# Five token tiles turned during the last convolution, and attention scores from split queries and keys

### Which function is being tuned?

```python
def first_block(x, ...):
    h = modulate(rms_norm(x, g_pre_mix), ...)
    uf, z, xs, B, C, dt = mixer_inputs(h, w_in, conv_w, conv_b, ...)  # 1792 channels convolved, then silu
    y, _, _ = ssd_bidir(xs, B, C, dt, ...)                            # state scan in both directions
    ...

def mla_mixer(x, cos, sin, w_in, q_norm, w_uq, kv_norm, w_ukv, w_o):
    ...
    q = (c_q @ w_uq).reshape(B, S, N_HEADS, 64 + 32)                  # 32 of them rotated
    kv = (c_kv @ w_ukv).reshape(B, S, N_HEADS, 64 + 64)
    for qs in range(0, S, 128):
        s = (q_nope @ k_nope + q_rope @ k_rope) * scale               # per head, keys up to qe
        p = softmax(where(causal, s, -inf))
        outs.append(p @ v[:, :qe])
    return concatenate(outs) @ w_o
```

### What was edited?

The last convolution is followed, inside `projections`, by the turning of token tiles 0 to 4, evicted by ScalarE alone; `ssd` turns only the other five and no longer mixes turning with the context states and the first decays. In `attention` queries and keys are kept as a high part (rounded to the type float32r) and a low part (the difference), and a score is the sum of three float32r products. There is one set of these tiles for two heads. The items of a pair go head by head, so that the head whose tile is refilled first has just been finished: keys are made after item 11, the first query tile after item 12, the second one after item 0 of the next pair, with the second head's keys kept in a spare tile until then.

```diff
@@ projections, TensorE
+                for s in range(2):
+                    pe.wait_ge(silud[s], NCTX + 1)
+                    pe.wait_ge(padded[s], NCV // 2 + 1)
+                for t in range(TURNED_EARLY):
+                    if t >= 2:
+                        pe.wait_ge(early_ev, t - 1)
+                    for f in range(10):
+                        last = pe.transpose(ps[3 * (t % 2) + f // 4][:, (f % 4) * P:(f % 4 + 1) * P], XF[:, f, t * P:(t + 1) * P], ident)
+                    last.then_inc(early_tr, 1)
@@ projections, ScalarE
+                for t in range(TURNED_EARLY):
+                    act.wait_ge(early_tr, t + 1)
+                    for b in range(3):
+                        w = 512 if b < 2 else 256
+                        last = act.activation(K.TOK[:, t, b * 512:b * 512 + w], ps[3 * (t % 2) + b][:, 0:w], ACT.Copy)
+                    last.then_inc(early_ev, 1)
                 silu(0, NCV // 2 - 1, 1, False)
...
+TURNED_EARLY = 5
...
-    turns = [NT + c for c in range(NTC)] + list(range(NT))
+    turns = [NT + c for c in range(NTC)] + list(range(TURNED_EARLY, NT))
+    NTURN = len(turns)
@@ ssd, TensorE (ScalarE and VectorE alike)
-                for n in range(NTC + 2):
-                    to_tokens(n)
-                to_tokens(NTC + 2)
-                context_state(0)
-                to_tokens(NTC + 3)
-                to_tokens(NTC + 4)
-                context_state(1)
-                for n in range(NTC + 5, NTT):
-                    to_tokens(n)
+                for n in range(NTURN):
+                    to_tokens(n)
+                for d in range(2):
+                    context_state(d)
@@ ssd, ScalarE, decays
-                        if u == NUC and h % 2 == 1:
-                            to_tokens(NTC + 2 + h // 2)
...
@@ attention
-PAIR_ITEMS = [(g, t, w) for g in (1, 0) for t in (4 * g + 3, 4 * g + 2, 4 * g + 1, 4 * g) for w in range(2)]
+def pair_items(p):
+    first = p % 2
+    return [(g, t, w) for g, heads in ((1, (first, 1 - first)), (0, (1 - first, first)))
+            for w in heads for t in (4 * g + 3, 4 * g + 2, 4 * g + 1, 4 * g)]
...
+            if p + 1 < HEAD_PAIRS and i == 11:
+                turns.append(("k", p + 1, 0))
+            if p + 1 < HEAD_PAIRS and i == 12:
+                turns.append(("q", p + 1, (p + 1) % 2))
+            if p > 0 and i == 0:
+                turns.append(("q", p, 1 - p % 2))
...
@@ attention, TensorE, scores
                     if c:
-                        pe.matmul(S[:, 0:c], q, key[:, 0:c], start=True, stop=True)
-
-                    pe.matmul(S[:, c:e], q, key[:, c:e], start=True, stop=False)
+                        for x, y, z in ((QH, KH, 0), (QH, KL, 1), (QL, KH, 2)):
+                            pe.matmul(S[:, 0:c], x[w][:, rows], y[w][:, 0:c], start=z == 0, stop=z == 2)
+                    for x, y, z in ((QH, KH, 0), (QH, KL, 1), (QL, KH, 2)):
+                        pe.matmul(S[:, c:e], x[w][:, rows], y[w][:, c:e], start=z == 0, stop=False)
@@ attention, ScalarE
+                    w = p % 2
                     act.wait_ge(item, n + 1)
-                    act.activation(K.KT[p % 2][0][0:64, :], bank(n)[0:64, :], ACT.Identity, bias=0.0)
-                    act.activation(K.KT[p % 2][1][64:P, :], bank(n)[64:P, :], ACT.Identity, bias=0.0).then_inc(k_ev, 1)
+                    act.activation(KH[w][ROWS[w], :], bank(n)[ROWS[w], :], ACT.Identity, bias=0.0).then_inc(k_hi, 1)
+                    if p >= 1:
+                        act.wait_ge(k2_lo, p)
+                    act.activation(second[ROWS[1 - w], :], bank(n)[ROWS[1 - w], :], ACT.Identity, bias=0.0).then_inc(k_ev, 1)
+
+                def second_keys(n, p):
+                    w = 1 - p % 2
+                    act.wait_ge(item, n + 1)
+                    act.wait_ge(k_ev, p + 1)
+                    act.activation(KH[w][ROWS[w], :], second[ROWS[w], :], ACT.Identity, bias=0.0).then_inc(k2_hi, 1)
+
+                def queries(n, p, w):
+                    act.wait_ge(q_full, query_number(p, w) + 1)
+                    act.activation(QH[w][:, :], whole[:, :], ACT.Copy).then_inc(q_hi, 1)
@@ attention, VectorE
                     dve.wait_ge(item, n + 1)
-                    dve.tensor_tensor(QT[p % 2][w][:, :], bank(n), K.CS[w][:, :], ALU.mult).then_inc(q_ev, 1)
+                    dve.wait_ge(q_lo, query_number(p, w))
+                    dve.tensor_tensor(whole[:, :], bank(n), K.CS[w][:, :], ALU.mult).then_inc(q_full, 1)
+
+                def low_queries(n, p, w):
+                    dve.wait_ge(q_hi, query_number(p, w) + 1)
+                    dve.tensor_tensor(QL[w][:, :], whole[:, :], QH[w][:, :].bitcast(F32), ALU.subtract).then_inc(q_lo, 1)
+                    if w != p % 2:
+                        dve.wait_ge(k2_hi, p + 1)
+                        dve.tensor_tensor(KL[w][ROWS[w], :], second[ROWS[w], :], KH[w][ROWS[w], :].bitcast(F32), ALU.subtract).then_inc(k2_lo, 1)
+
+                def low_keys(n, p):
+                    w = p % 2
+                    dve.wait_ge(item, n + 1)
+                    dve.wait_ge(k_hi, p + 1)
+                    dve.tensor_tensor(KL[w][ROWS[w], :], bank(n)[ROWS[w], :], KH[w][ROWS[w], :].bitcast(F32), ALU.subtract).then_inc(k_lo, 1)
...
                     elif kind == "s":
+                        if split is not None and i == 0:
+                            low_queries(*split)
+                            split = None
                         row_max(n, p, i)
+                        if split is not None:
+                            low_queries(*split)
+                            split = None
                         if len(done) >= 2:
                             copy_turned(*done[-2])
```

More of the change, by code:

```diff
@@ L421, in projections @@
         turned_sums = sb("tsum", [4 * 2 * NH, 4, P])
+        early_tr, early_ev = K.sem("pj_earlytr"), K.sem("pj_earlyev")
         pre, pre_a, csmm, ready, cs_ok, cs_out = (K.sem("sc_" + n) for n in ("pre", "prea", "mm", "ready", "ok", "out"))
@@ L971, in stage_b @@
                     last.then_inc(yd_mm, 1)
-                for n in range(NTC + 2):
+                for n in range(NTURN):
                     to_tokens(n)
-                to_tokens(NTC + 2)
-                context_state(0)
-                to_tokens(NTC + 3)
-                to_tokens(NTC + 4)
-                context_state(1)
-                for n in range(NTC + 5, NTT):
-                    to_tokens(n)
-                pe.wait_ge(ev_a, NTT)
-                pe.wait_ge(ev_v, NTT)
+                for d in range(2):
+                    context_state(d)
+                pe.wait_ge(ev_a, NTURN)
+                pe.wait_ge(ev_v, NTURN)
                 for u in range(NUC, NU + 1):
@@ L1022, in weighted @@
                     if u == NUC:
-                        pool.wait_ge(ev_a, NTT)
-                        pool.wait_ge(ev_v, NTT)
+                        pool.wait_ge(ev_a, NTURN)
+                        pool.wait_ge(ev_v, NTURN)
                     if u == NUC:
@@ L1119, in context_state @@
                     last.then_inc(st_v, 1)
-                for n in range(NTC + 4):
+                for n in range(NTURN):
                     to_tokens(n)
[L1123 to L1126, removed]
-                    to_tokens(n)
-                dve.wait_ge(ev_a, NTT)
-                dve.wait_ge(ev_v, NTT)
+                for d in range(2):
+                    context_state(d)
+                dve.wait_ge(ev_a, NTURN)
+                dve.wait_ge(ev_v, NTURN)
                 for u in range(NUC, NU + 1):
@@ L2309 @@
 HEAD_PAIRS = AH // 2
-PAIR_ITEMS = [(g, t, w) for g in (1, 0) for t in (4 * g + 3, 4 * g + 2, 4 * g + 1, 4 * g) for w in range(2)]
-NI = len(PAIR_ITEMS)
+def pair_items(p):
+    first = p % 2
+    return [(g, t, w) for g, heads in ((1, (first, 1 - first)), (0, (1 - first, first)))
+            for w in heads for t in (4 * g + 3, 4 * g + 2, 4 * g + 1, 4 * g)]
+NI = len(pair_items(0))
 def attention_turns():
@@ L2344, in attention @@
         wq_hi, wq_lo, wk_hi, wk_lo = K.wq_hi, K.wq_lo, K.wk_hi, K.wk_lo
-        QT = [[sb(f"QT{s}{w}", [P, L]) for w in range(2)] for s in range(2)]
+        QH, QL = ([sb(f"{n}{w}", [P, L], F32R) for w in range(2)] for n in ("QH", "QL"))
+        KH, KL = K.KH, K.KL
+        whole, second = sb("whole", [P, L]), sb("second", [P, L])
         zero = sb("zero", [P, 2, 16])
@@ L2353, in attention, with last_query, query_number @@
         w_in = [K.sem(f"at_w{s}") for s in range(2)]
-        (m_ok, w_ok, item, q_ev, k_ev, mx, ex, tT, tv, ta, pv, rs_ok, rb_ok, rt, ov, rope) = (K.sem("at_" + n) for n in (
-            "mask", "wok", "item", "qev", "kev", "mx", "ex", "tT", "tv", "ta", "pv", "rsok", "rbok", "rt", "ov", "rope"))
+        (m_ok, w_ok, item, q_full, q_hi, q_lo, k_ev, k_hi, k_lo, k2_hi, k2_lo, mx, ex, tT, tv, ta, pv, rs_ok, rb_ok, rt, ov, rope_hi, rope_lo) = (
+            K.sem("at_" + n) for n in (
```

(76 more changed lines are left out.)

### What does the profiler show before the change?

How to read it: one execution, slowest core, us unless ns; L and a number is a source line. 1 busy time by engine, 2 the same in 40 slices (tenths; PEclk the granted TensorE clock), 3 DMA queues, 4 the chain that set the end, 5 groups by cost and what they waited for, 6 DMA issues and landing times. The chain is left out here.

```text
span 3156.2 us, 42227 instructions
## 1 busy us (share of the span) xinstructions
PE 2728.8 (86%) x16267; PEld 1769.1 (56%) x16269; DVE 1512.5 (48%) x2421; ACT 962.5 (30%) x1707; POOL 313.3 (10%) x378
## 2 busy tenths in 40 slices
PE   6999888979999999989999895897887758988785
PEld 3778687758888878755555583332322642333221
DVE  4248886577777757834555554111111760111114
ACT  6212275453333344434344321010110630110004
POOL 0000075000000000211011000111110000111100
PEclk9999999989999999999999996899999868999998
DMA  8511043122332266520000317999999669999996
GB/s 325 195 54 33 22 167 149 57 67 90 107 115 103 91 229 228 166 92 11 7 4 4 114 51 304 422 409 424 425 423 397 233 250 420 400 424 424 425 419 265
DMA packets 198828, 674.24 MB, mean 214 GB/s; under 512 B 42256, under 2 KB 83671, under 8 KB 144863
## 3 DMA queue, kind: packets, MB, share of 16 engines
q1 hardware_dynamic: 180192, 637.92, 51.8%
q0 software_dynamic: 18432, 33.60, 2.8%
HBM read 624.82 MB, written 80.15 MB: 223 GB/s over the span
## 5 line engine op out<-in xcount | busy, mean ns | idle before, releaser
L3335 PE MATMUL psum<-moe_ring,hreg 128*32 128x512 f32 x2832 | 481.5, 629 | 38.9 <-DMA moe_top<-in_moe_w 20.9
L3440 DVE TENSOR_TENSOR ex_hb<-ex_sil,psum 128x256 f32<-128x256 f32 x64 | 27.0, 421 | 567.4 <-ACT ex_sil L3413 567.4
L3335 PE MATMUL psum<-x,hreg 128*32 128x512 f32 x848 | 231.2, 662 | 56.4 <-DMA moe_ring<-in_moe_w 34.1
L3335 PEld LDWEIGHTS psum<-moe_ring,hreg 128*32 128x32 f32 x2832 | 140.9, 116 | 242.9 <-issue 197.1
L1507 PE MATMUL psum<-gu_hi,x1r 128*128 128x512 f32 x712 | 226.4, 394 | 9.4 <-DVE x1r L1634 5.1
L1860 PE MATMUL psum<-dn_op 128*128 128x512 f32 x924 | 211.7, 392 | 4.3 <-DVE dn_op L1955 4.3
L3387 PE MATMUL psum<-moe_ring,hreg 128*32 128x512 f32 x1216 | 196.8, 607 | 18.0 <-issue 10.9
L1860 PEld LDWEIGHTS psum<-dn_op 128*128 128x128 f32 x924 | 174.5, 189 | 41.5 <-DVE dn_op L1955 5.1
L3335 PE MATMUL psum<-moe_top,hreg 128*32 128x512 f32 x416 | 195.3, 625 | 0.0
L3413 ACT ACTIVATE ex_sil<-psum 128x256 f32<-128x256 f32 x64 | 24.5, 384 | 557.5 <-PE psum L3335 557.5
L1507 PE MATMUL psum<-gu_hi,gu_er 128*128 128x512 f32 x504 | 158.6, 389 | 0.0
(11 more groups left out here) (643 smaller groups left out, 5759.2 us busy)
## 6 DMA issues: line engine op xcount, KB each, us to landing
moe_ring<-in_moe_w SPq DMA_DIRECT2D x244, 1024.0 KB, 22.2
x<-in_moe_w SPq DMA_DIRECT2D x84, 1024.0 KB, 20.4
moe_top<-in_moe_w SPq DMA_DIRECT2D x48, 1024.0 KB, 26.7
x<-in_w_down SPq DMA_DIRECT2D x77, 256.0 KB, 2.9
x<-midrow SPq DMA_DIRECT2D x77, 256.0 KB, 3.5
XF<-in_w_ada SPq DMA_DIRECT2D x19, 1024.0 KB, 6.7
moe_ring<-yrow SPq DMA_DIRECT2D x16, 1024.0 KB, 11.3
xrow<-x SPq DMA_DIRECT2D x24, 512.0 KB, 3.7
```

What stands on the lines that cost most here:

```text
L3335: last = pe.matmul(ps[i][r, :], xT[i][:, k, r], place[HOME[n, j]][:, kk * 512:(kk + 1) * 512], start=k == 0, stop=k == KD - 1)
L3440: dve.tensor_tensor(hb[i][:, :], sil[q % 2][:, :], ps[i][:, DE:2 * DE], ALU.mult).then_inc(hbd, 1)
```

### How fast was the old version?

| what | value |
|---|---|
| time, median of 3 | 3156.41 us (3155.97 to 3156.82) |
| profiled execution, its time | 3158.01 us |
| profiled execution, span | 3156.2 us |
| TensorE busy | 2728.8 us (86%) |
| VectorE busy | 1512.5 us (48%) |
| ScalarE busy | 962.5 us (30%) |
| 1440 to 1795 us: attention | TensorE busy 37 to 38 us of each 40, granted clock 1.00 |

### Faster or slower?

The kernel now needs 1.2% more time.

The changed kernel took 3196.55 us, the median of four (3194.21 to 3198.80), against 3156.61 us before: 40 us or 1.2% slower, ratio 1.0122 with a 95% interval of 1.011 to 1.0134. The profiled execution has a span of 3192.4 us, 36 us over that of before.

What follows compares the result with a forecast made beforehand. TensorE's stream and waits were taken to set attention's length: +4.5 us a pair less 2 saved, about 3 at the start, +23 us; early turning -6; sum +17, so 3173 us, range 3140 to 3196.

Steps and rivals of the forecast that it cites:

- Waits: +4.5 us a pair and 3 at the start: Attention: split refills of queries and keys make TensorE wait 4.5 us more a pair, about 3 us at the start.
- The forecast's terms for a pair: Attention waits: keys about 1.5 us, first query 2 to 3, second 2.5, smaller waits 1 to 2; about 3 exist.
- All of TensorE's work at full clock: Attention: TensorE, busy over nine tenths of the time at full clock, sets the length; no clock loss was priced.
- Products: 16 us less on TensorE: Attention scores: three split products instead of one float32 product save some 2 us a pair, 16 us in all.
- Early turning: 6 us less: State scan: first weighted product starts 6 to 7 us earlier without five turns; later transfer waits may take some: -6 us.
- The forecast delay of the last silu: End of the convolution: the last silu may come up to 1 us later, reducing the early turning's gain.
- The other side, splitting hidden under TensorE's work: Attention: splitting hides as refills do today, so 16 and 6 us are gained: 3134 us; faster by over 0.2%: 0.27.

### Why was the prediction wrong?

The forecast was 3173 us, 17 us slower, in a range of 3140 to 3196; measured were 3196.55 us, 40 us slower. The direction was right, the size less than half. The step that failed is the clock: the forecast added 39 us of waits to attention and still reckoned all of TensorE's work there at full clock. The low clock after the waits, a term that it put at nothing, is worth some 20 us.

The main cause of the slowdown: in attention the refill of queries and keys became a chain over three engines (VectorE's product, ScalarE's copy to the high part, VectorE's subtraction), and VectorE does it ahead of the copies of turned weights that TensorE needs next. TensorE's idle time in the stage went from 26.1 to 62.6 us, and its granted clock, 1.00 in the stage before, falls to 0.50 for some microseconds after these waits, 0.94 on average. With VectorE's subtractions for the queries and the second head's keys merely moved behind the copies the kernel took 3171.4 us (25 us back), with two of the remaining waits of each pair filled by unused products besides, 3161.4 us (35 of 40 back). With all of the subtractions left out and the order kept it took 3167.4 us (29 back).

- *Waits: +4.5 us a pair and 3 at the start, 39 us in all.* This held: the idle time grew by 36.5 us. Per pair the waits are 1.3 us for the keys (forecast 1.5), 2.7 at the turning of weights after the first query (2 to 3), 2.4 at the value product after the second (2.5), and one wait of 4.0 us stands at the start (3). The forecast's terms for a pair, less the 3 us that existed, add up to 4 to 6 us, 5 in the middle; it took 4.5.
- *All of TensorE's work at full clock.* This step failed. With the products alone changed, in the old order, TensorE was busy 12.8 us less in attention; in the changed kernel it was busy 7.8 us longer. The difference of 20.6 us is put down to the low clock. Two runs bear this out. With the three longest waits of a pair filled with unused products the clock went back to 1.00 and the kernel took 3179.9 us, 16.6 less, although TensorE did more. And with the subtractions moved and two waits of a pair filled, TensorE was busy 343.3 us at a clock of 1.00, some 327.5 without the 15.8 of the fillers: about as much as with the products alone changed (327.9).
- *Products: 16 us less on TensorE.* Right in direction, too large in size: with the products alone changed TensorE was busy 12.8 us less, attention was 8.5 us shorter, and the kernel 4.7 us faster (ratio 0.9985, 0.9975 to 0.9994). The forecast took 0.69 us for three products of 512 columns from the middle of a stream; at the head of an item three take 0.80 us.
- *Early turning: 6 us less.* Right in mechanism, and in size within the noise. Alone it made the kernel 5.9 us faster (ratio 0.9976, 0.9965 to 0.9987), 7.8 us at the end of the scan in its trace. The forecast delay of the last silu did not occur: five tiles' evictions end before the taps of the last convolution do.
- *The other side, splitting hidden under TensorE's work.* It did not happen, and moving the subtractions shows how much of it order alone gives: 25 us. What remains after that is a wait of 1.3 us a pair for the keys' low part, waits for ScalarE's exponentials, and the low clock. With the low clock gone too the kernel still takes 5 us more than before, though early turning and products alone had given 5.9 and 4.7; so by an estimate from these times some 15 us of the change's cost remain. To which part of it they belong is not shown; a second set of tiles was not tried.

The sum with measured terms, for attention: waits +36.5 (forecast 39), products -12.8 (forecast 16 less), clock +20.6 (forecast nothing), together +44.3 (forecast 23). The clock's term is what the stage's busy time leaves over, not a separate measurement. With -6 to -8 for early turning that is +36 to +38, by the spans +36; the median of the runs says +40, and the profiled run was the fastest of its four.

### What carries over to other kernels?

When an operand is split so that TensorE's product gets cheaper, price the making of the parts where it stands in each engine's order, not as busy time: here 5 us a pair of subtractions on VectorE, busy 55% of the stage before, cost more than the cheaper products gave (29 us came back without them; the products alone gave 5). Put such work behind what TensorE waits for next; that alone returned 25 of 40 us. And where a change adds waits to a stage that ran at full clock, look at whether the clock falls after them, and give it a term of its own: here it cost about half as much as the waits themselves (17 to 21 us against 36.5).

### What did the runs show of the hardware?

TensorE's clock fell in a stage where it was still busy 85% of the time (348 of 411 us). Ahead of the fall at 1628 us TensorE had been busy 0.45 of 2 us, and no single wait for VectorE in the stage was over 2.5 us; the clock then stood at 0.50 for some 3 us of work and returned to 1.00. The Trainium skill, page "TensorE: Matmul & The Clock Gate", Part 1, names 1.2 and 2.4 GHz as the two levels; the trace agrees in their ratio, with 0.50 and 1.00 of full speed. In the reordered kernel the clock was 0.96 on average in the stage, and 1.00 with one unused product of 512 columns in each of two waits of a pair.
